# A two-layer hybrid trunk on one core: written-out experts, redistributed head normalisation, later slot clearing, split final scaling

### What does this kernel compute?

```python
def rms_norm(x, g):
    y = x * lax.rsqrt(jnp.mean(x * x, axis=-1, keepdims=True) + EPS)
    return y * g

def odd_mixer(h, ...):                      # 8 heads of 128
    ...
    h_tilde = mlstm_chunkwise(q, k, vh, log_i, log_f)   # num / max(|nq|, exp(-m))
    hc = sigmoid(o) * h_tilde
    hc = rms_norm(hc, hnorm_g)              # over the 128 channels of each head
    return hc.reshape(b_, s_, MLSTM_WIDTH) @ w_out

def moe_swiglu(h, router, e_gate, e_up, e_down):
    ...                                     # combine: top 2 of 8, softmax of the two
    for e in range(N_EXPERTS):
        y = y + combine[..., e:e + 1] * swiglu(h, e_gate[e], e_up[e], e_down[e])

x = x + moe_swiglu(rms_norm(x, l1_norm2_g), ...)
return rms_norm(x, final_norm_g)
```

### What does the change do?

The loop over the experts is replaced by eight bodies in a row (the second round keeps its loop). For layer 1's heads, the mean plus epsilon moves from VectorE to GpSimd, and the scaling by the head's norm from VectorE to ScalarE, one turn later; VectorE reads nq from the bank without a copy. GpSimd clears the slots' source only after layer 1's first normalisation has scaled its rows. The last expert's right half is evicted by VectorE. Of the final rows, block 1 is multiplied with the gain ahead of its norm, and its two halves are then scaled by VectorE and ScalarE.

```diff
         def all_experts(engine, r, expert):
-            base = 0 if r is None else r * (NE // 2)
+            if r is None:
+                for e in range(NE):
+                    expert(r, e // 2, e % 2, e, e == NE - 1)
+                return
+            base = r * (NE // 2)
             expert(r, base, 0, 0, False)
             with engine.Fori(0, NE // 2 - 1) as i:
                 for q in (1, 2):
-                    expert(r, (i if r is None else base + i) + q // 2, q % 2, i * 2 + q, False)
+                    expert(r, base + i + q // 2, q % 2, i * 2 + q, False)
             expert(r, base + (NE // 2 - 1), 1, NE - 1, True)
...
                 sp.wait_ge(fin_ready, t + 1)
+                if t == 1:
+                    sp.wait_ge(sq_done, TT * 5 + 1)
                 sp.dma_start(out[0, t * P:(t + 1) * P, :], xn[:, t, :]).then_inc(stored, 16)
...
             zeros = hT[:, 0:4, :].rearrange("p a b -> p (a b)")
+            pool.wait_ge(xn_ready, 2 * 3)
             pool.memset(zeros, 0.0).then_inc(zeros_ready, 1)
...
             for h in range(H):
+                pool.wait_ge(hsq_ready, TT * h + TT)
+                pool.tensor_scalar(S3(32)[:, :, h], S3(31)[:, :, h], 1.0 / P, EPS, ALU.mult, ALU.add).then_inc(hvar_ready, 1)
                 pool.wait_ge(hvar_ready, h + 1)
                 pool.tensor_tensor(S3(33)[:, :, h], S3(32)[:, :, h], minus_half[:, 0:TT], ALU.pow).then_inc(hrstd_ready, 1)
...
-            for h in range(H + 2):
+            for h in range(H + 3):
...
-                if h >= 2:
+                if h >= 3:
+                    act.wait_ge(hrstd_ready, h - 2)
+                    for t in range(TT):
+                        v = hc[:, t, (h - 3) * P:(h - 2) * P]
+                        act.activation(v, v, ACT.Copy, scale=S3(33)[:, t, h - 3:h - 2]).then_inc(hn_ready, 1)
+                if 2 <= h < H + 2:
                     for t in range(TT):
                         act.wait_ge(hc_ready, TT * (h - 2) + t + 1)
...
-            def evict_outputs(pair, q):
+            def evict_outputs(pair, q, final):
                 act.activation(ye[0:CAP, 0:512], ps[2][0:CAP, :], ACT.Copy).then_inc(ye_left, 1)
-                act.activation(ye[0:CAP, 512:1024], ps[3][0:CAP, :], ACT.Copy).then_inc(ye_right, 1)
+                if not final:
+                    act.activation(ye[0:CAP, 512:1024], ps[3][0:CAP, :], ACT.Copy).then_inc(ye_right, 1)
...
             norm_squares(4)
+            act.wait_ge(moe_done, 5)
+            act.wait_ge(rstd_ready, TT * 4 + 2)
+            act.activation(xn[:, 1, 512:1024], xg_last[:, 512:1024], ACT.Copy, scale=ss[:, 2, 1:2]).then_inc(sq_done, 1)
...
-                    link(dve.tensor_copy(S3(22)[:, :, h], nq))
-                    link(dve.scalar_tensor_tensor(out=S3(23)[:, :, h], in0=S3(22)[:, :, h], scalar=-1.0, in1=S3(22)[:, :, h],
+                    link(dve.scalar_tensor_tensor(out=S3(23)[:, :, h], in0=nq, scalar=-1.0, in1=S3(21)[:, :, h],
                                                   op0=ALU.mult, op1=ALU.max))
-                    link(dve.tensor_tensor(S3(24)[:, :, h], S3(23)[:, :, h], S3(21)[:, :, h], ALU.max))
+                    link(dve.tensor_tensor(S3(24)[:, :, h], nq, S3(23)[:, :, h], ALU.max))
...
-                if 2 <= i < H + 2:
-                    h = i - 2
-                    dve.wait_ge(hsq_ready, TT * h + TT)
-                    dve.tensor_scalar(S3(32)[:, :, h], S3(31)[:, :, h], 1.0 / P, EPS, ALU.mult, ALU.add).then_inc(hvar_ready, 1)
-                if i >= 3:
-                    h = i - 3
-                    dve.wait_ge(hrstd_ready, h + 1)
-                    for t in range(TT):
-                        v = hc[:, t, h * P:(h + 1) * P]
-                        dve.tensor_scalar(v, v, S3(33)[:, t, h:h + 1], None, ALU.mult).then_inc(hn_ready, 1)
...
+                if final:
+                    dve.wait_ge(ysum_done, passed(pair, q, 1, 1))
+                    dve.wait_ge(ye_stored, passed(pair, q, 16, 16))
+                    dve.tensor_copy(ye[0:CAP, 512:1024], ps[3][0:CAP, :]).then_inc(ye_right, 1)
...
-            norm_scale(4)
+            norm_var(4, 0)
+            dve.wait_ge(moe_done, 4)
+            dve.tensor_tensor(xg_last, xres[:, 1, :], gfin[:, :], ALU.mult).then_inc(moe_done, 1)
+            norm_var(4, 1)
+            dve.wait_ge(rstd_ready, TT * 4 + 1)
+            dve.scalar_tensor_tensor(out=xn[:, 0, :], in0=xres[:, 0, :], scalar=ss[:, 2, 0:1], in1=gfin[:, :],
+                                     op0=ALU.mult, op1=ALU.mult).then_inc(fin_ready, 1)
+            dve.wait_ge(rstd_ready, TT * 4 + 2)
+            dve.wait_ge(moe_done, 5)
+            dve.tensor_scalar(xn[:, 1, 0:512], xg_last[:, 0:512], ss[:, 2, 1:2], None, ALU.mult).then_inc(fin_ready, 1)
```

More of the change, by code:

```diff
@@ L428, in bass_hybrid_trunk @@
         fin_ready = sem("fin_ready")
+        xg_last = ye[0:P, :]
         stored = sem("stored")
@@ L967, in expert @@
                     if u == 0 and not first_of_round:
-                        evict_outputs(pair - (1 - q), 1 - q)
+                        evict_outputs(pair - (1 - q), 1 - q, False)
                     kind, g = order[u // 2]
@@ L986, in expert @@
                 if final:
-                    evict_outputs(pair, q)
+                    evict_outputs(pair, q, True)
             def one_round(r):
@@ L1291, in _ @@
             dve.wait_ge(og_ready, 4)
-            for i in range(H + 3):
+            for i in range(H + 1):
                 if i < H:
```

### What does the profiler show before the change?

The page is one execution under the profiler, slowest core; times in us unless marked ns, Lnnn a source line. Parts: engine busy times, 40 slices in busy tenths (PEclk is TensorE's granted clock), DMA queues, the critical chain, the costliest instruction groups (busy, mean ns, idle before and its releaser), DMA issues.

```text
span 1455.4 us, 18942 instructions
## 1 busy us (share of the span) xinstructions
PE 1418.8 (97%) x7384; PEld 1200.4 (82%) x7384; DVE 1143.9 (79%) x955; ACT 949.4 (65%) x840; POOL 70.4 (5%) x96
## 2 busy tenths in 40 slices
PE   7999999999998999999999999999999999999997
PEld 6978999988887788888888878888878888888885
DVE  5885545445756888888888888888888889889996
ACT  4435443434554677877877777787777777778774
POOL 5000000003001200000000000000000000001300
PEclk9999999999999999999999999999999999999999
DMA  8621555558633899999999999999999999999990
GB/s 267 223 68 59 171 176 174 187 182 316 242 116 149 316 410 403 380 406 363 377 388 378 383 357 377 389 367 391 374 356 387 384 377 380 379 387 360 409 352 31
DMA packets 156768, 443.57 MB, mean 305 GB/s; under 512 B 7840, under 2 KB 44920, under 8 KB 156680
## 3 DMA queue, kind: packets, MB, share of 16 engines
q1 hardware_dynamic: 152040, 425.47, 77.2%
q0 software_dynamic: 4496, 16.32, 3.0%
q10 hardware_dynamic: 144, 0.52, 0.1%
HBM read 427.02 MB, written 15.27 MB: 304 GB/s over the span
## 4 chain that ended last, share of the span: by engine, by line
PE 93%; DVE 3%; ACT 1%; SPq 1%; issue 1%; DMA 1%; POOL 0%; POOLq 0%; DVEq 0%; ACTq 0%
PE bank L1932 21%; PE bank L1914 14%; PE bank L1908 14%; PE bank L1917 14%; PE bank L1579 7%; PE bank L1581 7%; PE bank L1580 7%; PE bank L1944 2%; PE bank L1508 1%; DMA ring<-in_l_w_in_dram 1%; PE bank L1661 1%; ACT l_w L767 1%; PE bank L1690 1%; SPq L563 0%; DVE l_w L1059 0%
## 5 line engine op out<-in xcount | busy, mean ns | idle before, releaser
L1365 DVE TENSOR_TENSOR w_lo<-ring,w_hi 128x2048 fp32r<-128x2048 f32 x336 | 768.1, 2291 | 108.8 <-ACT w_hi L941 108.5
L941 ACT ACTIVATE w_hi<-ring 128x2048 fp32r<-128x2048 f32 x336 | 644.2, 1918 | 139.4 <-PE bank L1908 92.1
L1908 PE MATMUL bank<-w_hi,x_hi 128*128 128x512 f32 x896 | 244.9, 395 | 2.5 <-issue 2.5
L1914 PE MATMUL bank<-w_hi,x_lo 128*128 128x512 f32 x896 | 240.2, 390 | 0.4 <-DVE x_lo L1423 0.4
L1917 PE MATMUL bank<-w_lo,x_hi 128*128 128x512 f32 x896 | 239.9, 390 | 0.0
L1059 DVE TENSOR_TENSOR l_w<-ring,l_w 128x2048 fp32r<-128x2048 f32 x62 | 142.2, 2294 | 115.6 <-ACT l_w L767 115.4
L1914 PEld LDWEIGHTS bank<-w_hi,x_lo 128*128 128x128 f32 x896 | 168.2, 188 | 36.6 <-DVE x_lo L1423 0.9
L1917 PEld LDWEIGHTS bank<-w_lo,x_hi 128*128 128x128 f32 x896 | 168.3, 188 | 35.4
L1908 PEld LDWEIGHTS bank<-w_hi,x_hi 128*128 128x128 f32 x896 | 164.4, 188 | 34.4 <-issue 3.3
L767 ACT ACTIVATE l_w<-ring 128x2048 fp32r<-128x2048 f32 x62 | 118.5, 1913 | 68.6 <-PE bank L1579 54.5
L1579 PE MATMUL bank<-n_hi,l_w 128*128 128x256 f32 x544 | 152.9, 281 | 3.3 <-DVE n_lo L1051 1.8
(11 more groups left out here) (310 smaller groups left out, 1269.2 us busy)
## 6 DMA issues: line engine op xcount, KB each, us to landing
ring<-in_l_e_gate_dram SPq DMA_DIRECT2D x56, 2048.0 KB, 10.3
ring<-in_l_e_up_dram SPq DMA_DIRECT2D x56, 2048.0 KB, 10.7
ring<-in_l_e_down_dram SPq DMA_DIRECT2D x56, 2048.0 KB, 10.9
ring<-in_l_w_in_dram SPq DMA_DIRECT2D x12, 1024.0 KB, 8.1
ring<-in_l_w_gate_dram SPq DMA_DIRECT2D x11, 1024.0 KB, 5.2
ring<-in_l_w_up_dram SPq DMA_DIRECT2D x11, 1024.0 KB, 8.0
ring<-in_l_w_in_dram SPq DMA_DIRECT2D x5, 2048.0 KB, 10.1
ring<-in_l_w_down_dram SPq DMA_DIRECT2D x5, 2048.0 KB, 7.7
```

Source lines behind the costliest of these rows:

```text
L941: act.activation(split_view(w_hi, u), unit_view(s, u), ACT.Copy).then_inc(hi_ready, 1)
L1365: dve.tensor_tensor(split_view(w_lo, u), unit_view(s, u), split_view(w_hi, u).bitcast(F32), ALU.subtract).then_inc(lo_ready, 1)
L1908: last = pe.matmul(o, x_hi[:, k, :], w[0][:, kk, :], start=(k == 0), stop=False)
L1914: pe.matmul(o, x_lo[:, k, :], w[0][:, kk, :], start=False, stop=False)
```

### What were the times without the change?

| what | value |
|---|---|
| time, median of 3 | 1456.84 us (1456.33 to 1457.54) |
| the profiled execution's own time | 1457.09 us |
| its span | 1455.4 us, granted clock 0.998 |
| PE busy | 1418.8 us (97%) |
| PEld, DVE, ACT, POOL busy | 82%, 79%, 65%, 5% |
| chain that ended last | PE 93%, DVE 3%, ACT 1%, issue 1% |
| the experts, 487 to 1443 us | PE busy 952.65 of 956.00 us, DMA share 0.95 |

### What was expected?

The prediction took TensorE to bound the kernel (chain of waits 93% PE). Its terms, -3.1 - 0.65 + 0.8 - 0.5 - 0.7 = -4.15 us, gave about 1452.8 us, 8 times in 10 between 1450.3 and 1455.8.

### Did it help?

New time over old: 0.9981, so close to no change.

The changed kernel took 1455.43 us (median of 12, 1454.14 to 1457.81) where the kernel before, run beside it, took 1458.2 us (1456.33 to 1463.73): the ratio is 0.9981, with a 95% interval of 0.9972 to 0.999, so some 2.8 us less. The profiled execution has a span of 1452.5 us. Its parts still read as before: PE busy 1418.6 us of the span (98%), DVE 78%, ACT 66%, POOL 5%.

A forecast was written before the change was run, and what follows sets the result against it.

The forecast's parts named there:

- loop: Experts written out: the loop's two closings, 1.55 us each, are no longer paid; 3.1 us less.
- clearing: Layer 1's first normalisation: GpSimd's memset no longer runs beside VectorE's second row scaling of 1.42 us; 0.65 us less.
- heads: Layer 1's heads: with ScalarE, GpSimd and ScalarE in sequence, about 2.5 us each against some 2.25; 0.8 us more.
- tail: Behind the last expert: second eviction beside the first, -0.5 us; last row's scaling in two halves, gain multiplied earlier, -0.7 us.

### Why the prediction came out as it did

The forecast was a gain of 4.15 us, at 1452.8 us with a range of 1450.3 to 1455.8; measured were 1455.43 us against 1458.2 us, ratio 0.9981 (0.9972 to 0.999). Direction and range held. The sum held less well: of its four steps, loop and clearing had the right sign and came out smaller, and heads and tail came out with the opposite sign. That the time still fell into the range, 0.4 us from its upper end, is in part luck: the tail missed by 3.3 us to one side and the heads by 1.3 us to the other. Two slips are small: the spacings that the forecast subtracts differ by 1.58 us, not 1.55, and the time before less its sum is 1452.7 us.

**The main cause is the loop over the experts.** With the experts written out and nothing else changed, the kernel took 0.9978 (0.9966 to 0.999) of the time before, as much as with the whole change; with everything else changed and the loop put back it took 1.001 (0.9997 to 1.0023). TensorE paces the experts, and at each closing of the loop the profile shows it standing still with nothing to wait for: 0.81 to 1.29 us in two traces of the kernel before, and no such gap with the experts written out. The Trainium skill's page "Runtime: NRT & Kernel Launch" says in "Instruction fetch mechanics" that a taken branch whose target is outside the two pages held forces a fetch before execution can go on. The gaps at the loop's closings agree with that; none of these runs shows the fetch itself.

**Size of that term: 3.1 us forecast, 2.55 us in the traces.** The forecast took the spacing within the loop, 118.95 us, as what a written-out boundary would cost. Written out, the spacings are 119.06 to 119.10 us, the last one aside: the two closings gave 2.9 us, and the other five boundaries, 0.03 to 0.15 us longer each, took nearly 0.4 us back. Why they are longer isn't shown. By the times, writing the experts out alone gained 3.2 us (1.5 to 5.0), which agrees with the 2.55 us. With the loop put back into the changed kernel the gaps were 2.43 and 2.77 us, in an execution 3 us above that kernel's median. Why they were longer there isn't settled.

**Tail: 1.2 us less forecast, 2.11 us more found.** This is the step that failed. It put the second eviction beside the first (-0.5 us) and halved the last scaling (-0.7 us), took each engine's work off the old timeline and left the rest where it was. But behind the last expert VectorE's program has a flag to load and a branch over the second round, which is only entered when an expert has more than 128 tokens. Before, ScalarE did both evictions, and VectorE, which had none, could go through the branch meanwhile. With an eviction on VectorE the branch comes after it, and the additions to the residual start 4.02 us after the last products begin instead of 1.13. With both evictions back on ScalarE they start after 1.13 us and the tail falls from 14.93 to 13.09 us; with the eviction left on VectorE and the second round's block and branch removed on every engine they start after 1.14 us and the tail is 12.70 us. So it is the branch over that block, 2.9 us of it, and no other work; what takes the time in the branch isn't shown. As the products are then all done, the additions run without gaps, which gives back 0.8 us.

The split scaling gained 0.5 of the 0.7 us forecast: from the last addition to the last scaled row it is 3.54 us instead of 4.05. The multiplication with the gain, moved ahead of the norm, was not free:

```profile
1445.11 1.22 DVE L1511 TENSOR_TENSOR ye<-xres,gfin 128x1024 f32<-128x1024 f32 x1
1445.28 2.02 POOL L667 TENSOR_TENSOR ss<-ss,minus_half 128x1 f32<-128x1 f32 x2 [81.73 <-DVE ss L1052]
...
1446.80 1.28 DVE L1514 SCALAR_TENSOR_TENSOR xn<-xres,ss,gfin 128x1024 f32<-128x1024 f32 x1 [0.41 <-POOL ss L667]
```

GpSimd's first power (the -0.5 of the final norm), which runs beside it, took 1.48 of these 2.02 us, where it took 0.58 us before, and VectorE idled 0.41 us for it; it took 1.48 to 1.55 us in all five traces with the multiplication there and 0.58 us in the three without.

Both stores then start within 0.5 us, and the end of the span comes 4.02 us after the last scaling instead of 3.11. In the changed kernel:

```profile
DMA to landing us min/median/max: 2.7/3.1/3.5
```

and before, where 2 us lay between the two stores:

```profile
DMA to landing us min/median/max: 2.6/2.6/2.6
```

So 0.5 us won by the scaling cost 0.9 us behind it: 3.98 to 4.07 us follow the last scaling in the five traces with the split, 3.08 to 3.11 us in the three without. No run moved the stores alone.

**Heads: 0.8 us more forecast, 0.46 us less found.** The forecast had the new queue right (squares on ScalarE, GpSimd, scalings on ScalarE), and GpSimd's small step at 0.15 us was 0.19 us. It gave no gain to the edit beside it, though it named the copy: nq, read from the bank without a copy first, takes 0.15 us and a hand-over out of the path from numerators to division in every head. With the normalisation put back on VectorE and that edit kept, the stretch from the first scores to the router takes 45.63 us, against 45.96 us with the whole change and 46.42 us before. The redistribution costs 0.33 us, and the copy's removal is worth 0.79 us. The forecast let the redistribution bring the last head out 1.5 us later and priced that at 0.8 us. The last head was scaled 24.70 us after the first scores with it and 23.02 us with the normalisation back on VectorE, so the delay, 1.7 us, was nearly foreseen, but TensorE felt only 0.33 us of it. The timeline of the changed kernel shows the queue:

```profile
442.05 0.19 POOL L693 TENSOR_SCALAR small<-small 128x2 f32<-128x2 f32 x1 [1.54 <-ACT xn L934]
...
442.32 0.69 POOL L695 TENSOR_TENSOR small<-small,minus_half 128x2 f32<-128x2 f32 x1
...
443.04 0.70 ACT L929 ACTIVATE work<-work,small 128x128 f32<-128x128 f32 x2 [1.08 <-POOL small L695]
```

ScalarE waits 1.08 us for GpSimd's two steps before it can scale this head.

**Clearing: 0.65 us less forecast, 0.36 us found.** The mechanism was right: VectorE's scaling took 1.41 us beside GpSimd's memset and 0.75 us without it. The Trainium skill's page "GPSIMD Engine Reference" says under "Key points" that GpSimd shares its SBUF interfaces with VectorE; these two durations agree. But TensorE fills its wait there with eight warm-up products, and it had not finished them when the rows were ready, so it takes only part of the gain.

In sum the traces have -2.55 - 0.36 - 0.46 + 2.11 = -1.3 us. Layer 0 differed by 2.8 us between executions of kernels that have the same code there, so that a single trace can't give the total; the ratio of the times says 2.8 us, 1.5 to 4.1. What fills the difference isn't settled.

### What carries over to other kernels?

Before giving an engine a piece of work at the end of a stage, look at what its program does next: control flow that an idle engine goes through for free lands on the critical path once the engine has work ahead of it. Writing out a loop is worth about the gap at each closing on the engine that paces, and the gap is read as issue in the chain. Where two edits share a stretch, undo one: layer 1's heads had gained 0.79 us by a copy's removal that nobody had priced, and lost 0.33 us by the redistribution.

### What did the runs show of the hardware?

- Of a wait that the profile puts down to TensorE (4.17 us at VectorE's additions), 2.9 us was the branch that VectorE itself went through: without branch and block the same wait was 1.28 us.
- TensorE's clock can fall behind an idle stretch, and not each time. TensorE idled 2.45 to 2.46 us ahead of layer 1's first transposes in every trace; in three of eight it then ran at the lower of its two levels (1.2 instead of 2.4 GHz) for some microseconds: eight warm-up products took 1.76 to 1.92 us instead of 1.06, and layer 1's first product came 0.55 to 1.64 us later. With the loop put back the granted clock was 0.50 from 342 to 344 us, and over a longer stretch (columns: stretch, its length, PE, PEld, DVE, ACT and POOL busy, granted clock, DMA share, GB/s):

```profile
330.00:350.00 20.00, 16.66 (x96) 14.92 (x96) 10.78 (x19) 9.04 (x14) 8.16 (x16) 0.91 0.70 254
```
